# Where the pieces of the gate projection stand among the attention steps of a two-layer hybrid backbone

## The chip, the cores and the metric

The kernel runs on one core of a Trainium2 chip. The metric is the device time of one execution, in microseconds (us), as the median of several runs. The engines are TensorE (matmul, PE in the rows), VectorE (DVE), ScalarE (ACT), GpSimd (POOL) and SyncE (SP), which issues nearly all transfers.

## The reference, cut to what matters

Two layers work on 512 latent tokens and, in layer 0, on 256 context tokens too. Layer 1 needs outputs for the latent tokens alone.

```python
def token_mixer(hl, hc, w_in, ...):
    zl = split_cols(hl @ w_in)            # one wide input projection; 'gates' are 4 * 1024 of its columns
    a = retention_branch(...)             # "ret": scores times decay, no softmax
    b = gla_branch(...)                   # "gla": gated linear attention
    c = gqa_branch(...)                   # "gqa": softmax attention, 4 heads of 64
    d = diff_branch(...)                  # "dif": two softmax maps of 32 per head, their difference
    return merge_branches([a, b, c, d], zl['gates'], w_branch, w_out)

def merge_branches(ys, gate_logits, w_branch, w_out):
    g = jax.nn.sigmoid(gate_logits.reshape(b, t, N_BRANCH, D_MODEL))
    m = g[:, :, 0] * (ys[0] @ w_branch[0])
    for i in range(1, N_BRANCH):
        m = m + g[:, :, i] * (ys[i] @ w_branch[i])
    return m @ w_out
```

The gate logits depend on the normalised input alone and are first used after all four branches. So their projection can be computed at any time before that. All is float32; a matmul against a weight is done as three (high part by high part, low by high, high by low).

## The kernel before, in words

Each layer runs the branches in the order ret, gla, gqa, dif. For each branch TensorE first computes the input projections (dense matmuls) and then goes through attention steps, in which it depends on VectorE and ScalarE. There are 32 gate tiles per layer (128 output columns each, 1024 deep). A tile's work on TensorE is cut into pieces: one for each segment of tokens (the first of 512 columns, in layer 0 a second of 256) and each half of the contraction (`j` 0 and 1). A piece is 12 matmuls: four blocks of 128 rows by three products. Two pieces with the same segment accumulate into one PSUM bank. I write `a` for a piece of the 512-column segment ("long") and `b` for one of the 256-column segment ("short"); `aa` and `bb` are both halves together.

`AMONG` (L46) says how many tiles a branch takes: 8, 10, 5 and 8. Some pieces are done early (`opening_tiles`, `early_parts`). The rest are spread by `gate_plan` (L190) over the branch's steps: `steps_of` gives 4 steps (gla 8) per block of 128 query tokens, so 24, 48, 24, 24 in layer 0 and 16, 32, 16, 16 in layer 1. `among(l, b, step)` (L664) issues the pieces of one step on TensorE, each through `gate_part` (L647), which waits for a free bank (6 or 7) at `j == 0` and for the split weights. The step loops are:

- retention (L742): two steps at a time are issued for each pair of heads, then the scores of the next pair (L754), then the value products (L723) of this pair, whose weights VectorE writes (L2122, L2127).
- gla (L935): eight steps for each query block, each followed by a level of four small score matmuls (L932). GpSimd prepares exponents (L1387), ScalarE takes the exponential (L1695), VectorE weights with them (L2294, L2295) and selects (L2308).
- gqa (L842): step n issues its pieces; an odd step then issues the scores (L791) of the next two heads. Then the probabilities of head n are transposed (L827), and in every second step the value products (L723) follow.
- dif (L842): step n issues the scores of head n+1 (L807, two maps), then its pieces, then the transposes of head n (L827), then in even steps the value products. In the second step of each block but the first, the output of the block before is turned back (L733) and normalised on VectorE (L2164 to L2175). A map's scores go to banks that the exponential (L1644) of the head before has to have read; the exponential waits for the maximum (L2155, L2156).

The order on every engine is written out in the program. ScalarE takes the finished logits out of PSUM in `keep_logits` (L1528, L1526), by the same plan. In gla ScalarE also computes the leading part of a later tile's weights after a tile is done (`leads_behind`, L1658), and GpSimd's turn for the remaining part (L1345) comes from the same plan (`taken_out`, L1370). Elsewhere GpSimd computes both parts (L1342, L1345) as halves come free. SyncE stores each tile's logits to HBM and streams weights through a ring of four.

Of the kernel before, what the change touches and what calls it, by code (L numbers as in the profile page):

```python
# [159 lines left out]
def gate_tiles(l):  # L160

    left, res = list(range(4 * KT)), {}
    for b in ORDER:
        res[b] = [left.pop(0) for _ in range(AMONG[l][b])]
    res["after"] = left
    return res


def gate_parts(l, tiles):

    return [(g, s, j) for g in tiles for s in range(len(segs(W[l]))) for j in range(2)]


def opening_tiles(l, b):

    return gate_tiles(l)[b][:2] if l > 0 and b == "ret" else []
# [13 lines left out]
def gate_plan(l, b, steps):  # L190

    parts = gate_parts(l, gate_tiles(l)[b][0 if b == "after" else len(opening_tiles(l, b)) + 1:])
    plan = [[] for _ in range(steps)]
    for n, part in enumerate(parts):
        plan[n * steps // len(parts)].append(part)
    return plan


# [40 lines left out]
def bass_hybrid_backbone(nc, A, out, marks):  # L239
# [6 lines left out]
    with ctx:  # L246
# [246 lines left out]
        def _(pe):  # L493
# [170 lines left out]
            def among(l, b, step):  # L664
                for part in gate_plan(l, b, steps_of(l, b))[step]:
                    gate_part(l, part)
# [646 lines left out]
        def _(pool):  # L1313
# [49 lines left out]
            def gla_exponents(l):  # L1363
                pool.wait_ge(*at(("free", ("cum", l, NT - 1))))
                pool.wait_ge(*at(("free", ("U", l, NT - 1))))
                plan = gate_plan(l, "gla", steps_of(l, "gla"))
                order = [(t, n) for t in range(NQ[l]) for n in range(len(LEVELS))]
                tiles, early = gate_tiles(l)["gla"][2:], gate_tiles(l)["gla"][0]

                def taken_out(g):  # L1370

                    if g == early:
                        return 0
                    step = max(n for n, parts in enumerate(plan) for part in parts if part[0] == g)
                    return step + (1 if step % 8 == 5 else 2)

                for m, (t, n) in enumerate(order):
                    if m >= 2:
                        t2, n2 = order[m - 2]
                        pool.wait_ge(*at(("qk", l, t2, n2 + 1)))  # L1380
                    h = LEVELS[n]
                    side = [G["dd"][m % 2][:, s].rearrange("p c (n s h) -> p c n s h", s=2, h=h) for s in range(2)]
                    for d in range(2):
                        bb = bT[:, 2 * d:2 * d + 2, t * P:(t + 1) * P].rearrange("p c (n s h) -> p c n s h", s=2, h=h)
                        border = bb[:, :, :, 0, h - 1:h] if d == 0 else bb[:, :, :, 1, 0:1]
                        ref = border.to_broadcast([P, 2, P // (2 * h), h])
                        pool.tensor_tensor(side[0][:, :, :, 1 - d], bb[:, :, :, 1 - d], ref, ALU.subtract)  # L1387
                        ins = pool.tensor_tensor(side[1][:, :, :, d], ref, bb[:, :, :, d], ALU.subtract)
                    ins.then_inc(*up("gla_dd", ("dd", l, t, n)))
                    for g in tiles:  # L1390
                        if taken_out(g - 2) + 1 == 8 * t + n or (taken_out(g - 2) + 1 == 8 * t + 7 and n == 6):
                            split_until(("g", l, g))
# [14 lines left out]
        def _(act):  # L1407
# [120 lines left out]
            def keep_logits(l, b, step):  # L1528

                logits_out(l, gate_plan(l, b, steps_of(l, b))[step])  # L1530
# [964 lines left out]
```

## Time and profile before

| | |
|---|---|
| median of 3 runs | 2730.15 us (2726.96 to 2737.42) |
| profiled execution, its own time | 2744.37 us |
| its span | 2742.6 us |
| TensorE busy | 2596.0 us, 95% of the span |
| VectorE busy | 1354.9 us, 49% |
| ScalarE busy | 714.2 us, 26% |
| GpSimd busy | 1472.9 us, 54% |
| chain that ended last | TensorE 80%, VectorE 10%, GpSimd 3%, ScalarE 3% |
| mean granted TensorE clock | 0.978 |
| DMA | 285.23 MB, mean 104 GB/s |

The profile is of one execution, which took 14 us more than the median of the timed runs. In the rows below a TensorE row's first number is when its first matmul began; matmuls overlap, so what a group costs is read from one start to the next start, not from the durations.

### The profile page before, as it was taken

What the parts mean: (1) busy time and instruction counts of PE and PEld (TensorE: products, weight loads), DVE (VectorE), ACT (ScalarE), POOL (GpSimd) and SP (SyncE); (2) the same over time, 40 slices, a digit from 0 to 9 for tenths busy, and PEclk for the clock granted to TensorE, in tenths of its full rate; (3) what the DMA queues carried; (4) which work ended last, traced back from release to release, by engine and by line L of the source; (5) the groups of instructions that cost most, each with busy time, mean ns of one, the idle gap of its engine ahead of it and who ended that gap; (6) DMA issues with size and microseconds to landing.
All of it is one profiled execution on the core that took longest, in us unless ns stands there. A gap on an engine that the chain in (4) does not pass through costs nothing.

```text
span 2742.6 us, 37892 instructions
## 1 busy us (share of the span) xinstructions
PE 2596.0 (95%) x15444; PEld 2141.7 (78%) x15444; DVE 1354.9 (49%) x1877; ACT 714.2 (26%) x1216; POOL 1472.9 (54%) x1375
## 2 busy tenths in 40 slices
PE   5999999998998999999999999998999889999999
PEld 2788887877876888888878888796777667888877
DVE  3522256543466867555574463326653767512231
ACT  4411333222254621111120121133331455211110
POOL 2533547522423436666669435546733436588886
PEclk8999999999999999999999999999999999999999
DMA  7422412311311844444433462312221227433322
GB/s 266 146 72 73 141 43 68 87 43 57 105 42 58 267 122 126 122 121 122 121 102 112 127 215 67 86 51 69 74 62 43 62 74 245 116 100 93 98 85 79
DMA packets 378210, 285.23 MB, mean 104 GB/s; under 512 B 10309, under 2 KB 338729, under 8 KB 377526
## 3 DMA queue, kind: packets, MB, share of 16 engines
q1 hardware_dynamic: 375744, 279.94, 34.2%
q8 instruction: 123, 2.02, 0.3%
q10 hardware_dynamic: 1686, 2.78, 0.3%
q14 instruction: 49, 0.40, 0.0%
q0 software_dynamic: 608, 0.09, 0.0%
HBM read 253.42 MB, written 29.36 MB: 103 GB/s over the span
## 4 chain that ended last, share of the span: by engine, by line
PE 80%; DVE 10%; POOL 3%; ACT 3%; issue 2%; DMA 1%; ACTq 0%; SPq 0%; DVEq 0%; POOLq 0%
PE ps L517 18%; PE ps L518 17%; PE ps L519 17%; PE ps L1191 3%; PE ps L723 3%; PE ps L561 2%; PE ps L563 2%; PE ps L562 2%; DVE ffl L2421 2%; PE ps L807 2%; PE ps L827 1%; POOL w_lo L1345 1%; PE ps L932 1%; POOL w_hi L1342 1%; PE ps L1140 1%
## 5 line engine op out<-in xcount | busy, mean ns | idle before, releaser
L1342 POOL TENSOR_TENSOR w_hi<-ring,tiny 128x512 fp32r<-128x512 f32 x480 | 537.5, 1120 | 1037.8 <-PE ps L519 626.9
L517 PE MATMUL ps<-hh,w_hi 128*128 128x512 f32 (+1 forms) x2320 | 848.4, 366 | 15.8 <-DVE hl L1998 9.5
L1345 POOL TENSOR_TENSOR w_lo<-ring,w_hi 128x512 fp32r<-128x512 f32 (+1 forms) x568 | 796.1, 1404 | 98.3 <-ACT w_hi L1546 60.3
L518 PE MATMUL ps<-hl,w_hi 128*128 128x512 f32 (+1 forms) x2320 | 823.7, 355 | 0.0
L519 PE MATMUL ps<-hh,w_lo 128*128 128x512 f32 (+1 forms) x2320 | 822.7, 355 | 0.0
L517 PEld LDWEIGHTS ps<-hh,w_hi 128*128 128x128 f32 x2320 | 444.6, 192 | 112.2 <-issue 27.2
L519 PEld LDWEIGHTS ps<-hh,w_lo 128*128 128x128 f32 x2320 | 444.5, 192 | 61.9
L518 PEld LDWEIGHTS ps<-hl,w_hi 128*128 128x128 f32 x2320 | 445.0, 192 | 58.5 <-issue 2.4
L1644 ACT ACTIVATE arena<-ps,tiny,vec 128x768 f32<-128x768 f32 (+1 forms) x120 | 108.7, 906 | 192.4 <-DVE tiny L2156 185.9
L2430 DVE SCALAR_TENSOR_TENSOR arena<-ps,vec,arena 128x511 f32<-128x511 f32 x66 | 43.6, 660 | 219.8 <-ACT arena L1810 219.0
L517 PE MATMUL ps<-ffh,w_hi 128*128 128x512 f32 x352 | 139.7, 397 | 12.8 <-DVE ffl L2421 11.4
L1810 ACT ACTIVATE arena<-ps,vec 128x768 f32<-128x768 f32 (+1 forms) x44 | 39.1, 888 | 424.5 <-PE ps L519 424.5
L1921 DVE SCALAR_TENSOR_TENSOR rope<-ring,tiny,rope 128x1024 f32<-128x1024 f32 x84 | 146.0, 1779 | 0.9
L519 PE MATMUL ps<-ffh,w_lo 128*128 128x512 f32 x352 | 137.2, 390 | 0.0
L518 PE MATMUL ps<-ffl,w_hi 128*128 128x512 f32 x352 | 137.1, 390 | 0.0
L561 PE MATMUL ps<-w_hi,hh 128*128 128x256 f32 x448 | 131.6, 294 | 3.7 <-POOL w_lo L1345 2.7
L1526 ACT ACTIVATE arena<-ps 128x512 f32<-128x512 f32 (+3 forms) x118 | 66.8, 568 | 249.6 <-PE ps L519 246.1
L563 PE MATMUL ps<-w_hi,hl 128*128 128x256 f32 x448 | 128.5, 287 | 0.0
L562 PE MATMUL ps<-w_lo,hh 128*128 128x256 f32 x448 | 128.5, 287 | 0.0
L2155 DVE TENSOR_REDUCE tiny<-ps 128x1 f32<-128x768 f32 (+1 forms) x120 | 101.4, 845 | 47.6 <-PE ps L791 30.1
L561 PEld LDWEIGHTS ps<-w_hi,hh 128*128 128x128 f32 x448 | 87.7, 196 | 10.5 <-issue 6.8
L517 PEld LDWEIGHTS ps<-ffh,w_hi 128*128 128x128 f32 x352 | 66.0, 188 | 36.9 <-DVE ffl L2421 15.6
(262 smaller groups left out, 3798.9 us busy)
## 6 DMA issues: line engine op xcount, KB each, us to landing
ring<-in_w_in SPq DMA_DIRECT2D x118, 512.0 KB, 4.0
ring<-in_w_mod SPq DMA_DIRECT2D x96, 512.0 KB, 3.9
ring<-in_w_up SPq DMA_DIRECT2D x88, 512.0 KB, 4.2
ring<-in_w_down SPq DMA_DIRECT2D x48, 512.0 KB, 3.7
ring<-in_w_out SPq DMA_DIRECT2D x32, 512.0 KB, 3.8
logits<-arena SPq DMA_DIRECT2D x32, 384.0 KB, 2.3
arena<-logits SPq DMA_DIRECT2D x32, 384.0 KB, 4.1
ring<-in_w_down SPq DMA_DIRECT2D x24, 384.0 KB, 3.2
```

The source lines that it names most:

```text
L517: pe.matmul(acc, wh[:, offset + k], hi[:, n, x:y], start=n == 0, stop=False)
L518: pe.matmul(acc, wh[:, offset + k], lo[:, n, x:y], start=False, stop=False)
L519: mm = pe.matmul(acc, wl[:, offset + k], hi[:, n, x:y], start=False, stop=n == whole - 1)
L561: pe.matmul(to, hh[:, n, ts], wh[:, :, k], start=n == 0 and bank_begins, stop=False)
L562: pe.matmul(to, hh[:, n, ts], wl[:, :, k], start=False, stop=False)
L563: mm = pe.matmul(to, hl[:, n, ts], wh[:, :, k], start=False, stop=n == KT - 1 and bank_ends)
L723: mm = pe.matmul(psum(("oT", l, b, t))[64 * s:64 * s + 64, P * c:P * c + P], vt, pt[s][:, m], start=m == key_tiles(t)[0], stop=m == NT - 1)
L1342: pool.tensor_tensor(wh[:, 0:count], w, one[:].unsqueeze(2).to_broadcast([P, count, P]), ALU.mult).then_inc(*up("w_lead", ("lead", key, j)))
L1345: pool.tensor_tensor(wl[:, 0:count], w, wh[:, 0:count].bitcast(F32), ALU.subtract).then_inc(*up("w_split", ("split", key, j)))
L1644: act.activation(prob[:, h % 2, m, lo:T], psum(key)[:, lo:T], ACT.Exp, scale=scale, bias=nmx[:, c:c + 1], accum_out=rsum[t % 2][:, 4 * m + ...
L1921: ins = dve.scalar_tensor_tensor(out=mod_sum[:, s], in0=w, scalar=cs[:, s, k:k + 1], in1=mod_sum[:, s], op0=ALU.mult, op1=ALU.add)
L2155: link(dve.tensor_reduce(nmx[:, c:c + 1], acc[:, lo:T], AX, ALU.max))
```

## The change

```diff
@@ gate_plan(l, b, steps)
     parts = gate_parts(l, gate_tiles(l)[b][0 if b == "after" else len(opening_tiles(l, b)) + 1:])
     plan = [[] for _ in range(steps)]
     for n, part in enumerate(parts):
-        plan[n * steps // len(parts)].append(part)
+        plan[n // 2 * 2 * steps // len(parts)].append(part)
     return plan
```

Parts come in the order (tile, segment, half), so 2k and 2k+1 are the two halves of one segment. Both now go to the step that the first had. The number of pieces, their order and what each computes stay. The plan of three loops, step by step ("-" is a step without a piece), worked out from the code:

```
dif, layer 1   before  a a a a a a a - a a a a a a a -
               after   aa - aa - aa - aa - - aa - aa - aa - -
gqa, layer 1   before  a - a - a - a - a - a - a - a -
               after   aa - - - aa - - - aa - - - aa - - -
dif, layer 0   before  aa b b a a b ba a b b a a bb a a b b a ab b a a b b
               after   aa bb - aa - bb aa - bb - aa - bb aa - bb - aa bb - aa - bb -
```

## Rows read from the trace of the kernel before

**Rows 1.** Windows, one attention stage each: length, busy time per engine, granted clock.
```profile
379.00:516.00 137.00, 131.31 (x965) 107.71 (x964) 91.22 (x161) 48.41 (x84) 94.05 (x184) 0.96 0.21 64
570.00:662.00 92.00, 82.53 (x622) 63.66 (x621) 42.91 (x82) 27.19 (x56) 20.04 (x18) 0.98 0.13 41
743.00:877.00 134.00, 126.12 (x866) 95.85 (x862) 91.05 (x193) 67.86 (x143) 38.28 (x32) 0.97 0.15 45
1863.00:1961.00 98.00, 88.24 (x564) 67.96 (x565) 71.81 (x115) 35.59 (x60) 73.41 (x132) 0.93 0.25 69
2003.00:2067.00 64.00, 61.81 (x465) 46.53 (x464) 35.24 (x58) 21.85 (x39) 23.15 (x20) 1.00 0.22 63
2134.00:2240.00 106.00, 96.71 (x598) 69.25 (x600) 72.69 (x129) 51.50 (x91) 36.64 (x31) 0.95 0.18 53
```

**Rows 2.** Timeline of TensorE, dif, layer 1: start, duration, line, idle before.
```profile
2163.91 1.56 PE L807 MATMUL ps<-arena 32*128 32x512 f32 x8
2165.40 0.50 PE L517 MATMUL ps<-hh,w_hi 128*128 128x512 f32 x1
...
2168.26 0.81 PE L827 MATMUL ps<-small,arena 128*128 128x128 f32 x6
...
2170.47 0.70 PE L807 MATMUL ps<-arena 32*128 32x512 f32 x2
...
2175.78 1.56 PE L807 MATMUL ps<-arena 32*128 32x512 f32 x8
...
2183.52 1.56 PE L807 MATMUL ps<-arena 32*128 32x512 f32 x8 [1.04 <-ACT arena L1644]
...
2188.66 1.56 PE L807 MATMUL ps<-arena 32*128 32x512 f32 x8 [2.72 <-ACT arena L1644]
2190.15 0.58 PE L517 MATMUL ps<-hh,w_hi 128*128 128x512 f32 x1
```

**Rows 3.** Windows, the stretch behind that idle time.
```profile
2190.20:2194.00 3.80, 3.80 (x11) 2.98 (x11) 2.51 (x6) 2.14 (x4) 0.00 (x0) 0.55 0.00 0
```

**Rows 4.** Timeline of TensorE: a short piece in dif, then two long pieces together.
```profile
797.51 0.39 PE L517 MATMUL ps<-hh,w_hi 128*128 128x256 f32 x1
...
799.05 0.82 PE L827 MATMUL ps<-small,arena 128*128 128x128 f32 x6
...
2005.08 0.50 PE L517 MATMUL ps<-hh,w_hi 128*128 128x512 f32 x1
...
2010.66 0.82 PE L827 MATMUL ps<-small,arena 128*128 128x128 f32 x6
```

**Rows 5.** Timeline of TensorE, gqa, pairs of steps in layer 0 and layer 1.
```profile
606.15 1.56 PE L791 MATMUL ps<-arena 64*128 64x512 f32 x8
...
610.27 0.85 PE L827 MATMUL ps<-small,arena 128*128 128x128 f32 x6 [1.75 <-ACT arena L1644]
...
612.51 0.39 PE L517 MATMUL ps<-hh,w_hi 128*128 128x256 f32 x1
...
2018.60 1.56 PE L791 MATMUL ps<-arena 64*128 64x512 f32 x8
...
2025.78 1.56 PE L791 MATMUL ps<-arena 64*128 64x512 f32 x8
```

**Rows 6.** Timeline of VectorE, retention, layer 1: one pair of heads.
```profile
1749.75 0.69 DVE L2122 SCALAR_TENSOR_TENSOR arena<-ps,arena 128x512 f32<-128x512 f32 x1 [6.73 <-PE ps L723]
...
1751.62 0.41 DVE L2127 SCALAR_TENSOR_TENSOR arena<-ps,arena 128x256 f32<-128x256 f32 x1
```

**Rows 7.** Timeline of gla: TensorE in layer 0, VectorE in layer 1.
```profile
442.34 0.50 PE L517 MATMUL ps<-hh,w_hi 128*128 128x512 f32 x1
...
445.29 1.16 PE L932 MATMUL ps<-arena 64*128 64x128 f32 x16
...
1881.78 0.74 DVE L2308 COPY_PREDICATED arena<-mask,ps 128x512 f32<-128x512 uint8 x1
...
1883.23 0.72 DVE L2308 COPY_PREDICATED arena<-mask,ps 128x512 f32<-128x512 uint8 x1
```

## The prediction

> **What bounds the kernel now.** I read the page first: TensorE is busy for 95% of the span and carries 80% of the chain that ended last. So whatever TensorE does is paid for, and its idle time is what could be won or lost. Next I read the windows by stage [rows 1]: in the attention stages TensorE is idle for 6 us of 137 (gla, layer 0), 9 of 92 (gqa, layer 0), 8 of 134 (dif, layer 0), 10 of 98, 2 of 64 and 9 of 106 (layer 1). VectorE and ScalarE are busy there for 35 to 75% and wait much of the time, so these stages are chains of latencies (scores, maximum, exponential, transposes, values), and the gate pieces lie in the gaps. The question for each step is what TensorE has to do in it, and how long the chain of the others takes without it. The longer of the two is the step's length.
>
> **The pieces.** A long piece alone costs 2.86 us from its start to the next group's start (2165.40 to 2168.26) [rows 2], a short one 1.54 us (797.51 to 799.05), two long ones together 5.58 us (2005.08 to 2010.66) [rows 4]. The second of a pair so costs 2.72, and short pairs come, by the same saving, to about 2.95. I take 2.75 for a long piece put behind another, since a group behind a group of another kind starts a little late and both ends of that go. The saving of some 0.1 to 0.2 us per pair is real, and I come back to it.
>
> **dif, layer 1.** Three lengths of a step are in the rows, from scores to scores. An even step with one long piece and the value products took 6.6 us (2163.91 to 2170.47) and had no idle time: TensorE bounds it. An empty step took 5.15 us (2183.52 to 2188.66), of which TensorE was idle for 2.72 until the exponential was done: the chain bounds it [rows 2]. An odd step with one long piece has scores 1.5, piece 2.86, transposes 0.75, at times 0.3 of turning back: 5.1 to 5.4, so the piece lies just in the gap and is free; I take 5.25. The third step of a block, behind the normalising on VectorE, took 7.7 us (2175.78 to 2183.52) with a piece and 1.04 us of idle time still in it; there the chain bounds, with a piece or without.
>
> Before, over steps 0 to 13: eight at 5.25 (0, 1, 3, 5, 7, 9, 11, 13), four at 6.6 (2, 4, 8, 12), two at 7.7 (6, 10): 42.0 + 26.4 + 15.4 = 83.8 us. After: even steps with two pieces are 6.6 + 2.75 = 9.3 (2, 4, 6; in 6 the 1.04 us of idle time go too, 7.7 - 1.04 + 2.75 = 9.4); step 0 without value products 7.9; odd ones with two (9, 11, 13) 1.5 + 5.6 + 0.85 = 7.95; empty ones 5.15 (1, 3, 5, 7, 8, 12), and 10 at 7.7. That is 28.0 + 7.9 + 23.9 + 30.9 + 7.7 = 98.4. The difference is **+14.5 us**. In words: seven pieces leave a gap that would have hidden most of them and stand behind another piece, fully exposed, less what the steps that they leave can shrink.
>
> **dif, layer 0.** The same lengths over steps 0 to 14, with short pieces at 1.54. Before: the first 7.9, seven odd ones at 5.15 on average (36.1), even ones by their work (scores 1.5, transposes 0.75, values 1.46 and the pieces) 5.3, 6.6, 8.0, 5.3, 6.6, 6.6 and 7.0 (45.4): 89.4. After: `aa` in an even step 9.3 (6, 10), in an odd one 7.9 to 8.05 (0, 3, 13), `bb` in an even one 6.7 (8, 12), in an odd one 5.3 (1, 5), empty 5.2 (2, 4, 7, 9, 11) and 7.0 (14): 18.6 + 23.9 + 13.4 + 10.6 + 26.0 + 7.0 = 99.5. So +10.1. The nine steps of the context tokens are shorter (a chain near 3 us against work of 0.9 to 1.5 without a piece); by the same count they give +4. Together **+14 us**.
>
> **gqa.** Here a pair of steps is the unit, and a piece helps only in the even step, between the two transposes. A pair without a piece there had 1.75 us of idle time and took 6.4 us (606.15 to 612.51). With a long piece in it a pair took 7.2 us (2018.60 to 2025.78) [rows 5], or 7.65 where the turning back lies in it. So a long piece there exposes 1.0 us, and behind another it exposes 2.75: each costs 1.75 more. In layer 1 four are moved so: **+7 us**. In layer 0 a cycle of six steps had `a` even 1.0, `a` odd 2.95, `b` odd 1.6, `b` even 0: 5.55; now `aa` even 3.75, `bb` odd 3.1: 6.85. Four cycles, the last shorter: **+4 us**.
>
> **Retention.** Steps go in twos, so in layer 0 the change only shifts pieces between pairs of heads; no pair is left empty: **-1 us**. In layer 1 pairs held `aa, a, a, a` twice (5.66 and 2.96 each: 29.1 us); now they hold `aa, aa, -, aa, aa, -, aa, -`, 28.3 us and three empty ones. In those TensorE has nothing between the value products and the next scores, which wait for VectorE's two heads: 1.9 to 2.3 us (1749.75 to 1752.0) [rows 6], taken as 2.1. 28.3 + 6.3 - 29.1 = **+5.5 us**.
>
> **gla.** A level alone and a piece alone cost 0.65 and 2.95 us (442.34 to 445.29), 16 matmuls of two levels take about 1.1 [rows 7], so putting two pieces together saves 0.3: 18 times in layer 0, 9 in layer 1, -5.4 and -2.7. Against it, VectorE can be two levels ahead (`ql` and `kl` are double), and then needs 1.45 to 1.6 us a level (1881.78 to 1883.23) [rows 7] where TensorE needs 0.55. The third level in a row waits 1.2 us, a fourth 1.0 more. Counting such places, with 0.5 where the outputs lie between: 9 to 10 us in layer 0 and 13 to 14 in layer 1, in place of waits of about 8 and 11 now. **+1 and +2 us**, each between -5 and +8, the least sure terms, as GpSimd's and ScalarE's turns for later weights move with the plan and the rows show no run of four levels. If GpSimd comes late with a split, TensorE waits in `gate_part` for it, and every level behind with it.
>
> **What else moves.** Logits go out of PSUM by the same plan, a step earlier; 0.4 to 0.6 us of ScalarE each, beside TensorE's second piece, so nothing. SyncE stores them behind that and has no more to do. The split of a tile needs the halves of the tile two before, which are now free sooner and needed a step sooner; in dif, layer 1, GpSimd does nothing but splits, 31 instructions in 36.64 us [rows 1], so four for a tile take some 4.7 us, against 13 between tiles: hidden; if not, up to 4.7 us at a time. Nothing behind the stages can give the time back, since TensorE bounds there.
>
> **The clock.** Behind the 2.72 us of idle time the granted clock was 0.55 in the next 3.8 us [rows 3], the 1.2 GHz level for most of it, which cost the step there 1.6 us (its piece's matmuls ran at half speed). Today's stages hold about ten such drops (0.93 to 0.98 in rows 1). The change makes some ten more empty steps with over 2.5 us of idle time in the two dif stages, often with a dense `aa` behind them. The short idle times (1 to 2 us) mostly did not bring one. Between none and 1.6 us for every empty step of dif, gqa and retention (0 to 40 us); I take five more that cost 1 us net: **+5 us**, near the low end, as half of a drop falls in steps that the chain bounds anyway.
>
> The Trainium skill, "TensorE: Matmul & The Clock Gate", section "A second HAM failure mode: psum-queue depth-cycling", says that frequent small idle times between groups of matmuls make the clock swing between its levels and that the way down and up again is what costs. By that rule each empty step would pay, which is the second rival; rows 3 bear it out for the long idle time only.
>
> **Sum.** 14.5 + 14 + 7 + 4 - 1 + 5.5 + 1 + 2 + 5 = **+52 us**. On the profiled execution, 2744.4 + 52 = 2796. That execution stands 14 us over the median; on the median it is 2730 + 52 = **2782 us**.
>
> **The rivals.**
>
> - *Half of it (2755 us, 18%).* Only the dif stages lose, and in gqa, retention and gla the waits that exist now are merely moved: 28.5 less 4 of savings. For it: in gla the buffers let the engines run ahead. Against: the 1.75 us of idle time in gqa is plain.
> - *The clock falls behind each empty step (2810 us, 15%).* About 20 more drops (9 in dif layer 1, 10 in layer 0, some in gqa and retention) at 1.6 us: 47 + 32 = +79. For it rows 3; against, the shorter idle times without a drop.
> - *The other side (2717 us, 4%).* One mechanism: groups change less often. 57 pairs are newly put together, at 0.1 to 0.3 us each (the 0.3 in gla, 27 of them): -11 to -14. It decides if empty steps cost nothing, that is if TensorE runs ahead of the chain and idles no more than now. The 2.72 us in rows 2 speak against it.
> - *The change does nothing that can be measured (2730 us, 5%).* Steps go in twos in retention already; if the waits in dif were covered by something that I misread, the same.
>
> **How the numbers follow.** The forecast has 58%, with a range of its own of 2768 to 2798. A measurement of this kernel tells about 0.5% (14 us) from no change, so slower means over 2744. Forecast, half and clock lie above: 91%. The rest is 3% faster and 6% the same. The range of 8 in 10 takes the forecast's and most of both neighbours: 2755 to 2808.
>
> **What would show it.** In dif, layer 1, scores every 5.15 us in an empty step with 2.7 us of idle time, and 9.3 in an even step with 24 gate matmuls; the stage 106 us now, about 120 then. gqa, layer 1, 64 to about 71, with 1.75 us idle before L827 in four pairs. In retention, layer 1, three waits of about 2 us at L754 for L2127. TensorE's busy time nearly the same and all of the loss as idle time and clock; the clock's mean at about 0.97. Wrong if the stages keep their length, if gla alone moves by more than 8 us, or if more than ten new drops show.

## The result and the profile after

The changed kernel took 2837.1 us (median of 4 runs, 2835.7 to 2852.8) against 2732.0 before: a ratio of 1.039, with a 95% interval of 1.037 to 1.042. It is 105 us slower. I had forecast 2782, that is +52, with a range up to 2808: the sign was right, the size was half, and the time lies outside the range.

The page of the profile after, its first lines (columns as in the page before):

```profile
span 2836.3 us, 37892 instructions
PE 2616.4 (92%) x15444; PEld 2161.4 (76%) x15444; DVE 1351.4 (48%) x1877; ACT 714.9 (25%) x1216; POOL 1477.0 (52%) x1375
```

The instructions are the same in number, and TensorE is busy for only 20 us more. The span grew by 94 (this execution took a little less over its "before" than the medians say); the rest of it is idle time of TensorE. By stage, in windows of the trace after (length, then busy time of TensorE's matmuls, of its weight loads, of VectorE, ScalarE and GpSimd, then the granted clock, the DMA engines' share and GB/s), the order being gla, gqa, dif of layer 0, then retention, gla, gqa, dif of layer 1:

```profile
376.00:517.00 141.00, 125.36 (x958) 105.69 (x958) 92.25 (x160) 48.43 (x84) 93.73 (x183) 0.97 0.19 57
572.00:664.00 92.00, 78.65 (x599) 61.46 (x596) 41.87 (x78) 26.47 (x54) 18.32 (x16) 0.98 0.13 41
750.00:903.00 153.00, 130.27 (x856) 98.99 (x852) 92.28 (x193) 67.09 (x141) 37.97 (x31) 0.93 0.13 40
1738.00:1800.00 62.00, 55.64 (x520) 46.21 (x519) 16.61 (x35) 5.92 (x11) 28.09 (x25) 1.00 0.30 86
1896.00:2017.00 121.00, 94.80 (x571) 75.57 (x570) 71.13 (x116) 36.23 (x60) 75.47 (x133) 0.86 0.24 66
2058.00:2133.00 75.00, 63.81 (x449) 48.41 (x447) 34.35 (x57) 22.28 (x39) 23.19 (x20) 0.95 0.19 53
2205.00:2337.00 132.00, 111.08 (x605) 79.39 (x606) 69.15 (x132) 52.76 (x93) 38.88 (x31) 0.81 0.15 44
```

These answer to [rows 1]. In dif, layer 1, the 106 us became 132: idle time grew from 9 to 21 us, and the clock fell from 0.95 to 0.81. A mean clock of 0.81 over 132 us is 50 us at the lower level. In gla, layer 1, 98 became 121, idle time went from 10 to 26, the clock from 0.93 to 0.86. This stage I had priced at +2.

Measured from the first score (or level) matmul of a stage, the traces give the lengths below. Retention and gqa run to the first matmul of the next stage, so they include the dense projections behind them; gla runs to its own last matmuls and dif to the first matmul of the merge. "Throttled" is the time at the lower clock level, from the same records as the clock column.

| stage | before | after | difference | forecast | throttled before, after |
|---|---|---|---|---|---|
| gla, layer 0 | 136.1 | 141.2 | +5.1 | +1 | 11.1, 9.6 |
| gqa, layer 0 | 172.0 | 178.0 | +6.0 | +4 | 6.8, 10.2 |
| dif, layer 0 | 148.9 | 170.5 | +21.6 | +14 | 8.3, 20.5 |
| retention, layer 1 | 150.7 | 158.5 | +7.8 | +5.5 | 0.0, 3.4 |
| gla, layer 1 | 97.9 | 120.1 | +22.2 | +2 | 13.7, 34.1 |
| gqa, layer 1 | 130.3 | 146.8 | +16.5 | +7 | 4.9, 21.9 |
| dif, layer 1 | 117.8 | 141.5 | +23.6 | +14.5 | 12.2, 49.8 |

Now dif, layer 1, step by step. The timeline of TensorE after, behind an empty step (start, duration, line, idle before):

```profile
2225.49 2.93 PE L807 MATMUL ps<-arena 32*128 32x512 f32 x8 [2.81 <-ACT arena L1644]
2228.35 0.80 PE L517 MATMUL ps<-hh,w_hi 128*128 128x512 f32 x1
...
2235.36 0.82 PE L827 MATMUL ps<-small,arena 128*128 128x128 f32 x6
...
2237.57 1.56 PE L807 MATMUL ps<-arena 32*128 32x512 f32 x8
...
2242.74 2.93 PE L807 MATMUL ps<-arena 32*128 32x512 f32 x8 [2.81 <-ACT arena L1644]
```

The empty step (2237.57 to 2242.74) took 5.17 us, as in [rows 2]. The step with two pieces took 12.1 us (2225.49 to 2237.57), where I had 9.3. The missing 2.8 us are in two places: the scores right behind the idle time took 2.86 us instead of 1.49, and the pieces 7.0 instead of 5.6. The windows around them say why:

```profile
2222.20:2225.40 3.20, 0.48 (x5) 0.24 (x3) 1.96 (x4) 2.19 (x5) 0.41 (x1) 0.87 0.70 194
2225.40:2232.20 6.80, 6.71 (x19) 4.36 (x20) 3.86 (x9) 2.78 (x5) 0.00 (x0) 0.56 0.10 28
```

For 6.8 us behind the idle time the granted clock was 0.56, nearly all of it the 1.2 GHz level, while TensorE was busy throughout. In [rows 3] the clock was low for 3.8 us and cost 1.6. So one empty step costs up to 2.8 us of clock in the step behind it, and nearly always TensorE bounds that step, since the new plan puts `aa` there (in this stage one empty step has another empty one behind it).

### The profile page after: what moved, and what is told of

The parts are those of the page before. It is cut to its first block, busy times and chain, and to the rows that moved or that the text cites. A ratio compares the mean times of both kernels' runs of the same rounds, so it can differ in the third digit from the quotient of the medians.

```text
span 2836.3 us, 37892 instructions
## 1 busy us (share of the span) xinstructions
PE 2616.4 (92%) x15444; PEld 2161.4 (76%) x15444; DVE 1351.4 (48%) x1877; ACT 714.9 (25%) x1216; POOL 1477.0 (52%) x1375
## 4 chain that ended last, share of the span: by engine, by line
PE 78%; DVE 12%; POOL 3%; ACT 3%; issue 2%; DMA 2%; ACTq 0%; SPq 0%; DVEq 0%; POOLq 0%
PE ps L517 17%; PE ps L518 17%; PE ps L519 16%; PE ps L723 3%; PE ps L1191 3%; PE ps L561 2%; PE ps L562 2%; PE ps L563 2%; PE ps L807 2%; DVE ffl L2421 2%; POOL w_lo L1345 1%; PE ps L827 1%; POOL w_hi L1342 1%; ACT arena L1644 1%; PE ps L1140 1%
## 5 line engine op out<-in xcount | busy, mean ns | idle before, releaser
L827 PE MATMUL ps<-small,arena 128*128 128x128 f32 x416 | 64.4, 289 | 40.9 <-DVE arena L2165 15.6
L1387 POOL TENSOR_TENSOR arena<-arena 128x128 f32<-128x128 f32 x140 | 61.3, 438 | 68.2 <-DVE arena L2295 51.6
```

Of the source, the lines that this page charges most:

```text
L827: mm = pe.transpose(acc[:, m * P:(m + 1) * P], prob[:, h % 2, 0, m * P:(m + 1) * P], ident)
```

## Experiments

### One branch at a time

Four kernels have the new plan in a single branch; the edit for dif, the others alike:

```diff
-        plan[n * steps // len(parts)].append(part)
+        m = n // 2 * 2 if b == "dif" else n
+        plan[m * steps // len(parts)].append(part)
```

> The new plan in the dif branch alone, the other branches as before. Theory 1 (each branch loses by itself, by what its own stages show between the two traces): the two dif stages grew by 21.6 and 23.6 us, so about +45 us over before. Theory 2 (the loss is one of the whole: the clock falls more often because all stages idle more): clearly under +35 us here, and the four single branches add up to well under +105.

> The new plan in the gla branch alone. Theory 1: +27 us (5.1 in layer 0, 22.2 in layer 1), nearly all in layer 1. What I predicted blind for it: +3 us. Theory 2: under +15 us.

> The new plan in the gqa branch alone. Theory 1: +22 us (6.0 and 16.5). What I predicted blind: +11 us. Theory 2: near +11.

> The new plan in the retention branch alone. Theory 1: +8 us, all in layer 1. Blind: +4.5 us, as three waits of 2.1 us less what pairing saves. Theory 2: +4 to 5.

| branch | us | over before (2733.0) | ratio, 95% |
|---|---|---|---|
| dif | 2782.7 | +49.6 | 1.0181 (1.0154 to 1.0208) |
| gla | 2762.6 | +29.6 | 1.0120 (1.0094 to 1.0147) |
| gqa | 2755.9 | +22.9 | 1.0088 (1.0067 to 1.0109) |
| retention | 2741.9 | +8.9 | 1.0032 (1.0015 to 1.0049) |

The sum is 111 us, against 105 for all at once, which is the same within the intervals: the branches lose each by itself, and theory 2 falls. The traces say the same: in the kernel with dif alone, the dif stages grew by 21.7 and 25.5 us and the others stayed within 5. So my working by stages had the right form, and the fault is in the terms: dif 28.5 forecast and 50 measured, gqa 11 and 23, gla 3 and 30, retention 4.5 and 9.

### How much of it is the clock

This kernel is the changed one with matmuls in the empty steps, whose result nobody reads. They need a bank that is free and take nothing from the other engines (`latest[0]` is the bank of the last piece, 6 or 7, so `13 - latest[0]` is the other):

```diff
+                    latest[0] = 6 + (s if len(ends) > 1 else g % 2)
                     for sem, n in room(("g", l, g, s), 6 + (s if len(ends) > 1 else g % 2)):
...
+            latest = [6]
+
+            def keep_busy(l, count):
+                bank = 13 - latest[0]
+                pe.wait_ge(*at(("free", tenant[bank])))
+                for k in range(count):
+                    pe.matmul(ps[:, 512 * bank:512 * bank + 512], hh[:, k % KT, 0:P], hh[:, k % KT, 0:LAT], start=True, stop=True)
...
                     among(l, b, n)
+                    if not gate_plan(l, b, len(order))[n] and (b == "dif" or n % 2 == 0):
+                        keep_busy(l, (7 if b == "gqa" else 11 if n % 2 else 6) if t < TL else 3)
```

> The changed kernel, with matmuls whose result is never read in the empty steps of dif and in the even empty steps of gqa (11, 6, 7, or 3 of 512 columns, about as long as the idle time there; they stand where a piece stood). Theory clock: the idle time alone is what the chain costs and stays, but the clock no longer falls there (throttled time in dif and gqa of 102 us down to under 30), so the time falls by 25 to 35 us against the changed kernel, to about 2806. Theory idle (the step lengths are what cost, the clock falls in stretches that the chain bounds anyway): the time stays at 2837, or rises where the fill is too long.

It took 2809.9 us (ratio to before 1.0290, 1.0272 to 1.0309): 27 us less than the changed kernel, though work is added. The throttled time of the four stages went from 102 us to 14. Timeline of TensorE in it, dif, layer 1 (L816 is L807 of before, L671 the fill, L836 the transposes, L732 the value products):

```profile
2209.29 1.56 PE L816 MATMUL ps<-arena 32*128 32x512 f32 x8 [0.22 <-ACT arena L1655]
...
2218.57 1.56 PE L816 MATMUL ps<-arena 32*128 32x512 f32 x8
2220.06 2.80 PE L671 MATMUL ps<-hh 128*128 128x512 f32 x11
...
2223.74 1.56 PE L816 MATMUL ps<-arena 32*128 32x512 f32 x8 [0.23 <-ACT arena L1655]
```

The step with two pieces is now 9.28 us (2209.29 to 2218.57), my 9.3. The empty step, full of matmuls, is still 5.17 (2218.57 to 2223.74). So the chain's length and the exposed piece were right, and the clock was the missing term. The four stages together are now 38.5 us over before (15.3 and 10.0 in dif, 3.2 and 10.0 in gqa), where my terms without the clock gave 39.5. That agreement is partly luck: dif, layer 1, came out below its term and gqa, layer 1, above. In dif, layer 1, the steps themselves are no luck. Over the 14 steps that I had added up the filled kernel took 98.4 us from scores to scores, my figure, and the changed one 108.3. The kernel before took 86.1 in them for my 83.8, with one drop of the clock, and it has one more before these steps and one behind them (12.2 us of throttled time in the stage, against 3.4 in the filled kernel). So the fills take away some clock loss of the kernel before too, and what they give back is not exactly the clock's share in the 105 us.

A second one fills retention's empty pairs (7 matmuls) and gla's third and fourth levels (6 and 4 in layer 1, 3 in layer 0) too:

```diff
+                    if not any(gate_plan(l, b, 2 * len(order))[2 * n:2 * n + 2]):
+                        keep_busy(l, 7)
...
+                        step, plan = 8 * t + n - 1, gate_plan(l, "gla", steps_of(l, "gla"))
+                        if step >= 2 and n >= 3 and not plan[step] and not plan[step - 1]:
+                            keep_busy(l, (6 if plan[step - 2] else 4) if l > 0 else 3)
                         level(t, n)
```

> The changed kernel filled as before in dif and gqa (2810 us), and also in retention's empty pair (7 matmuls) and in gla in front of the third (6) and fourth level (4) behind a pair in layer 1, 3 in layer 0. Theory clock in gla: of 34 us of throttled time in gla of layer 1 about 20 go, with 10 us, and 2 to 4 in retention: about 2798. Theory idle only: 2810 or above, as each fill delays a level.

2802.1 us (1.0253, 1.0237 to 1.0268), another 8 us, of the 12 that the clock theory asked for. Gla of layer 1 went from 119.8 to 112.0 us, its throttled time from 34.1 to 10.2, and retention of layer 1 from 159.9 to 156.8. So of the 105 us the fills give back 35, through the clock; 70 are left. By stage this trace shows 64 of them over before: 28.5 in dif (16.8 and 11.7), 12.9 in gqa (2.8 and 10.1), 6.1 in retention of layer 1 and 16.7 in gla (2.6 and 14.1). My terms without the clock were 28.5, 11, 5.5 for this layer of retention, and 3, so most of what neither they nor the clock explain is in gla.

### What holds gla

Behind a pair of pieces gla of layer 1 now has up to four levels in a row. In [rows 7] a level needs 1.45 us of VectorE, from which I had a third level 1.75 us behind the second. The timeline of TensorE after shows 4.0:

```profile
1945.38 1.16 PE L932 MATMUL ps<-arena 64*128 64x128 f32 x16
1949.90 0.71 PE L932 MATMUL ps<-arena 64*128 64x128 f32 x8 [3.35 <-DVE arena L2295]
1951.55 1.23 PE L932 MATMUL ps<-arena 64*128 64x128 f32 x8 [0.94 <-DVE arena L2295]
```

VectorE and GpSimd in the same stretch:

```profile
1946.91 1.44 DVE L2294 TENSOR_TENSOR arena<-arena 128x256 f32<-128x256 f32 x1
1948.27 1.48 DVE L2295 TENSOR_TENSOR arena<-arena 128x256 f32<-128x256 f32 x1
...
1950.43 0.43 DVE L2294 TENSOR_TENSOR arena<-arena 128x256 f32<-128x256 f32 x1
...
1950.79 0.62 DVE L2295 TENSOR_TENSOR arena<-arena 128x256 f32<-128x256 f32 x1
```
```profile
1946.80 2.67 POOL L1345 TENSOR_TENSOR w_lo<-ring,w_hi 128x512 fp32r<-128x512 f32 x2 [3.91 <-ACT w_hi L1546]
```

GpSimd waited 3.91 us for ScalarE's lead of the weights, which stands in ScalarE's order behind the logits of the pair. Then it split both halves in 2.67 us, just when VectorE weighted the third level, and L2294 and L2295 took 1.44 and 1.48 us beside it, in place of the 0.43 and 0.62 of a level later. The Trainium skill, "SBUF — State Buffer", section "SBUF: two separate sides", says that GpSimd and a VectorE operation with two SBUF inputs hold one pair of ports exclusively, each for a whole instruction. The trace agrees: GpSimd's two operations took 1.3 and 1.4 us, and each of the two VectorE operations ended 0.3 us behind the GpSimd operation beside it (1948.35 behind 1948.07, 1949.75 behind 1949.47). Before, a second piece often lay over this.

To test it, GpSimd's part for these tiles was cut to 8 elements a row, in both kernels (this leaves most of the weights' low part out):

```diff
                     pool.wait_ge(*at(("lead", key, j)))
+                    if key[0] == "g" and led_by_act(key):
+                        pool.tensor_tensor(wl[:, 0:1, 0:8], w[:, 0:1, 0:8], wh[:, 0:1, 0:8].bitcast(F32), ALU.subtract).then_inc(
+                            *up("w_split", ("split", key, j)))
+                        continue
```

> The changed kernel without nearly all of GpSimd's rest of the weights (L1345) for the gla tiles that ScalarE leads: it computes 8 elements a row of them in place of 512, so the gate logits lack their third product's right operand. Theory split (in gla each pair of pieces is followed by logits, lead and split one after the other, 2.7 us of GpSimd that also slow VectorE, before the next exponents): the loss of gla goes, 20 us or more against the changed kernel, and more than the same edit gives before. Theory levels (VectorE's pace in runs of empty levels): the edit gives the same few us in both kernels.

> The same left out in the kernel before, as the control. Theory split: 5 to 10 us faster than before, so the gap between the two kernels shrinks by 15 us or more. Theory levels: the gap between the two stays at 105.

2812.7 us (1.0298) and 2723.2 us (0.9966): 24 us less than the changed kernel, 11 less than the kernel before. The gap between the two shrank from 105 to 89.5, by 15.6, near what the split theory asked for, though by the intervals of the four times it is uncertain by some 10 us. And gla of layer 1 alone says less: 120.1 to 100.6 us and 97.9 to 84.4. Its gap is still 16.2 of 22.2. Nor is what the edit gives there the split alone: throttled time goes with it, from 34 to 8 us in the changed kernel and from 14 to 1 in the kernel before. The levels in the changed kernel without the split:

```profile
1935.22 1.16 PE L932 MATMUL ps<-arena 64*128 64x128 f32 x16
1937.66 0.72 PE L932 MATMUL ps<-arena 64*128 64x128 f32 x8 [1.27 <-DVE arena L2299]
1939.32 0.72 PE L932 MATMUL ps<-arena 64*128 64x128 f32 x8 [0.94 <-DVE arena L2299]
```

The third level is 2.0 us behind the second, the fourth 1.7: close to my 1.75 and 1.55. So the pace was right, and the split's 2 us were missing, at four of the third levels of this stage; the others come as far behind the second with the split as without it. What was wrong beside that is the other side: I had set these waits against 11 us of waits of before, which I took to be of the same kind. They were largely the split too: without it the idle time of gla, layer 1, is 2.9 us in place of 9.8 in the kernel before and 17.3 in place of 26.2 in the changed one. The split so costs 7 us of idle time before and 9 after, and of the 16.4 us that the change adds the levels' pace makes 14.4.

Then I tried to move the preparation out of the way, three levels later:

```diff
-                    return step + (1 if step % 8 == 5 else 2)
+                    return step + (1 if step % 8 == 5 else 2) + 3
...
-                    leads_behind(l, gate_plan(l, "gla", steps_of(l, "gla"))[step])
+                    if step >= 3:
+                        leads_behind(l, gate_plan(l, "gla", steps_of(l, "gla"))[step - 3])
```

> The changed kernel with both parts of the weight preparation of the gla tiles (ScalarE's lead, L1546, and GpSimd's rest, L1345) three levels later, so that it falls beneath the next pair of pieces and not in front of the third level behind a pair. Nothing is left out. Theory contention (the third level waits because L2294 and L2295 take 1.4 us each beside GpSimd's L1345, in place of 0.43, and because exponents come behind the split): the third level comes 2.0 us behind the second in place of 4.0, gla of layer 1 falls from 120 to about 105 us, the run to about 2820. Theory order (what holds the levels is ScalarE's logits in front of its exponentials): gla stays above 115 us.

A miss: 2845.9 us (1.0412, 1.0396 to 1.0427), 9 us slower, most of it in gla of layer 0 (141.2 to 147.5 us); gla of layer 1 took 122. GpSimd's timeline shows that the split still began in front of a third level:

```profile
1953.34 2.67 POOL L1345 TENSOR_TENSOR w_lo<-ring,w_hi 128x512 fp32r<-128x512 f32 x2 [4.02 <-ACT w_hi L1546]
```

ScalarE works in order, and three steps later its lead stands behind the logits of the next pair. So the split came behind that pair, with the same 4 us wait. By its number the order theory's forecast (above 115 us) came true, but the edit did not move the split out of the way, so the run does not decide between the two, and shows only that the lead has to be ahead of the next logits. So, one level later and ahead of them:

```diff
-                    return step + (1 if step % 8 == 5 else 2)
+                    return step + (1 if step % 8 == 5 else 2) + 1
...
+                    if step >= 1:
+                        leads_behind(l, gate_plan(l, "gla", steps_of(l, "gla"))[step - 1])
                     keep_logits(l, "gla", step)
-                    leads_behind(l, gate_plan(l, "gla", steps_of(l, "gla"))[step])
```

> The changed kernel with the weight preparation of the gla tiles one level later, and on ScalarE in front of the next logits, so that it can't fall behind another pair of pieces as it did with three levels (2846 us, the third level still 4.0 us behind the second). Now ScalarE takes the logits, then the exponential that already waits, then the lead; GpSimd's rest comes some 0.6 to 1.2 us later. Theory contention: the third level gets away before L1345 begins and comes 2 to 3 us behind the second, the fourth is late instead where there is one; 3 to 8 us faster than the changed kernel, 2830 to 2834. Theory that the serial chain (logits, lead, rest) is what counts, wherever it stands: the runs of four levels stay at 7.3 us and the time at 2837.

2827.3 us (1.0340, 1.0312 to 1.0368; its runs lie between 2819 and 2842), 10 us less than the changed kernel, with nothing left out; the two intervals just touch. Gla of layer 1 is 110.6 us in place of 120.1, though the profiled execution was the slowest of its four. TensorE's levels there:

```profile
1925.10 1.16 PE L932 MATMUL ps<-arena 64*128 64x128 f32 x16
1927.60 0.72 PE L932 MATMUL ps<-arena 64*128 64x128 f32 x8 [1.34 <-DVE arena L2296]
1930.46 0.71 PE L932 MATMUL ps<-arena 64*128 64x128 f32 x8 [2.15 <-DVE arena L2296]
```

The third level is 2.0 us behind the second and the fourth is late instead (2.9), as the contention theory said. In the other three runs of four levels within a block neither is late (1.9 and 1.7 us), and in the one run of three the third comes 2.9 us behind the second, in place of 4.5. No run of four takes 7.3 us any more, which the serial chain asked for (the one shown takes 6.0).

### A plan that uses the gaps

The rows said where a piece costs nothing. In gqa an odd step's piece hides nothing, an even step's most. So, from the kernel before, with pieces in even steps only in gqa of layer 0, and other steps left empty in dif of layer 1:

```diff
+    if (l, b) == (0, "gqa"):
+        for n, part in enumerate(parts):
+            plan[6 * (n // 4) + (0, 2, 4, 4)[n % 4]].append(part)
+        return plan
+    if (l, b) == (1, "dif"):
+        for step, part in zip([n for n in range(steps) if n not in (8, 12)], parts):
+            plan[step].append(part)
+        return plan
```

> The kernel before with pieces only where a gap is: in gqa, layer 0, all in even steps (per tile a, -, a, -, bb, -), in dif, layer 1, the two steps without a piece are 8 and 12 in place of 7 and 15. By the lengths of the rows: 2.5 us for each of four tiles in gqa, 2.6 in dif and a clock drop less: 10 to 14 us faster than before. If pieces in odd steps of gqa cost as little as those in even ones: no change.

2719.0 us against 2734.2: a ratio of 0.9951 (0.9938 to 0.9963), faster than both kernels. Window of gqa, layer 0, in it:

```profile
566.00:657.00 91.00, 89.01 (x689) 70.66 (x686) 45.04 (x88) 28.00 (x59) 22.97 (x20) 1.00 0.14 46
```

Idle time is 2 us where [rows 1] have 9, and the stage up to the first dif scores is 159.2 us in place of 172.0. That is 12.7 us, where I had put 10. The edit in dif brought nothing: 118.2 us against 117.8, not the 2.6 less that the lengths of [rows 2] promised. Timeline of TensorE in it, step 8, now empty (L815 is L807 of before, L835 the transposes, L731 the value products):

```profile
2170.59 1.56 PE L815 MATMUL ps<-arena 32*128 32x512 f32 x8
2173.41 0.85 PE L835 MATMUL ps<-small,arena 128*128 128x128 f32 x6 [1.26 <-DVE arena L2194]
2174.19 1.53 PE L731 MATMUL ps<-arena 128*64 128x128 f32 x24
2176.76 1.56 PE L815 MATMUL ps<-arena 32*128 32x512 f32 x8 [1.04 <-ACT arena L1652]
```

An empty even step took 6.17 us here and 6.23 in step 12, not 5.15, against 6.57 with a piece: behind a short odd step its transposes wait as well as the next scores. So each of the two shifts gave back 0.3 to 0.4 us and not 1.4. And the clock still dropped three times, in other places (13.7 us of throttled time for 12.2). Then the same gqa plan, with 11 unread matmuls in the two empty steps of dif:

```diff
                     among(l, b, n)
+                    if b == "dif" and not gate_plan(l, b, len(order))[n]:
+                        keep_busy(l, 11)
```

> The kernel before with its gqa pieces of layer 0 in even steps only (as in the version that gave 2719, whose other edit in dif moved its stage by nothing) and 11 matmuls that nobody reads in the two empty steps of dif, layer 1 (7 and 15). If the idle time of an empty step brings the clock down in the kernel before, too: 2 to 3 us under 2719. If not: 2719.

2718.7 us (0.9941, 0.9927 to 0.9955): the same. The stage had 13.7 us of throttled time, as much as in the kernel before (12.2). The drop behind step 7 is gone, but there are still three: one at the stage's beginning, and two behind waits of 1.0 us, which the fill doesn't touch. The gain of both kernels is that of gqa, layer 0.

## Why the prediction was right or wrong

- **TensorE sets the length, the branches add up.** Right. The four single branches sum to 111 us for 105.
- **The lengths of a step in dif.** Right where the rows had shown them: 5.17 for 5.15 in an empty one, 9.28 for 9.3 in an even one with two pieces, once the clock was held up. I used 5.15 for every empty step, and an even one can take 6.2.
- **The clock.** The step that failed first. I took +5 us ("five more that cost 1 us net", "near the low end"); the fills give back 35. Three things in it were wrong. The number: the seven stages of the table have 57 us of throttled time before and 149.5 after, as much more as 13 or 14 stretches of the 6.8 us shown above, where I had put five of the 3.8 us in [rows 3]; more than ten was my own sign of being wrong. I said that half of a drop falls in steps that the chain bounds; it falls in the scores and the `aa` behind the empty step, which nothing hides. And I took 1.6 us for a drop, less the half that the chain hides; where the idle time is 2.8 us and scores at half speed follow, it is 2.8. The rival of the clock (2810) had the mechanism, at too low a price and chance.
- **gla.** The step that failed as badly: +3 us in two layers, +30 measured. The pace of the levels was nearly right (2.0 and 1.7 us for 1.75 and 1.55). The subtraction was wrong. In layer 1 I set waits of 13 to 14 us after against 11 before. Measured they are 26.2 and 9.8, and without the split 17.3 and 2.9: the waits of before were largely GpSimd's split beside VectorE, which the change keeps and which I left out of the waits after. The clock, which I had not counted in gla at all, comes on top (34 us of throttled time for 14; the fills gave back 8 us in this stage). I had named the split as a risk ("If GpSimd comes late with a split"), as a wait of TensorE in `gate_part`, and bounded the term at 8. By the paragraph's own figures the two terms would also not have been +1 and +2: with the savings of 5.4 and 2.7 us set against the waits they are about -4 and 0.
- **gqa.** The term was +11, the branch lost 23. With the fill 13 are left, so most of the miss is again the clock. The rest I had overlooked: in the pair behind the turning back, TensorE waits for VectorE's normalising, not for the exponential. Timeline of TensorE after, layer 1:

```profile
2085.47 1.56 PE L791 MATMUL ps<-arena 64*128 64x512 f32 x8
...
2090.85 0.99 PE L827 MATMUL ps<-small,arena 128*128 128x128 f32 x6 [2.79 <-DVE arena L2165]
2091.77 2.83 PE L723 MATMUL ps<-arena 128*64 128x128 f32 x24
2094.53 1.72 PE L791 MATMUL ps<-arena 64*128 64x512 f32 x8
```

  2.79 us of idle time where [rows 5] had 1.75, in the block's third step; then the value products at half speed, 2.76 us for 1.46. The pair took 9.1 us, where I had 6.4. Filled it took 7.64, which is also what such a pair took before, with a piece in it. So taking the piece out of there gave back nothing, where I had counted 1.0 us; three such places are the 3 us between my +7 and the 10 of the filled kernel.
- **Retention.** Right in kind and nearly in size. An empty pair waits as I said, for 2.15 us:

```profile
1755.19 1.53 PE L723 MATMUL ps<-arena 128*64 128x128 f32 x24
1758.86 1.61 PE L754 MATMUL ps<-arena 64*128 64x128 f32 x24 [2.15 <-DVE arena L2127]
```

  +7.8 us for +5.5 in layer 1, with 6.3 us more of idle time, as I had put (3.7 to 10.0), and 3.4 us of throttled time; the branch alone, +8.9.
- **Pairing saves TensorE time.** The rival of the other side counted on it. In retention of layer 0, where no pair of steps is empty, the stage is 209.5 us for 209.6, so there is next to nothing of it. In gla it is there: in layer 0 TensorE was busy for 4.8 us less (125.9 for 130.7), near the 5.4 that I had put, at about the same throttled time. The idle time grew by 9.9 us and swallowed it.
- **The range.** It reached to the clock rival and left both misses out at once. Each of the two had its upper bound in the text (40 us for the clock, 8 for gla in each layer); the range used neither, and gla's 30 us lie beyond its bound too.

What stays open: how the cost in gla splits exactly, where the levels' pace, GpSimd's split and the clock lie over each other and each edit moved more than one of them; and what part of the 35 us the fills would also give the kernel before.

## What to carry to other kernels

Filler work for a latency-bound loop belongs one piece to a gap: the second piece in the same gap is paid in full, and the gap that it left mostly stays as long as its chain. Price an empty gap by what comes behind it too, the clock that falls on the dense work and the other engines' work that the filler used to cover. And look at which of the gaps is really idle: moving four tiles' pieces in gqa into the steps with idle time gained 13 us.

## What the runs showed of the hardware

- Idle times of 2.8 us between short groups of matmuls brought the granted clock to 0.56 for the next 6.8 us, though TensorE was busy in them; with 3 to 11 dense matmuls in the gap, whose result nobody reads, the throttled time of the four stages fell from 102 to 14 us and the kernel took 27 us less. Work that computes nothing can pay.
- Two VectorE operations on SBUF operands, which took 0.43 and 0.62 us a level later, took 1.44 and 1.48 us beside GpSimd's subtraction on SBUF operands.
